# Where sixteen adaLN columns are summed: ten of them moved onto TensorE, into attention and the mixer's boundary

## The chip, the cores and the metric

The kernel runs on one core of one Trainium2 chip. The metric is the device time of one execution in microseconds (us); less is better. Times inside an execution are counted from the start of its profiled span. Engines are named as the profile names them: PE (TensorE), DVE (VectorE), ACT (ScalarE), POOL (GpSimd), SP (the queue that issues most transfers).

## What is computed

Two transformer parts on 256 tokens of width 1024, in float32. The first block is modulated by a condition `c` (adaLN), and the change is about that modulation:

```python
mod = jax.nn.silu(c) @ w_ada[i] + b_ada[i]
shift_m, scale_m, gate_m, shift_f, scale_f, gate_f = jnp.split(mod, 6, axis=-1)
h = modulate(rms_norm(x, g_pre_mix[i]), shift_m, scale_m)
p = h @ w_in[i]
# RWKV-7 mix -> y_a, dilated window attention -> y_b
merged = jax.nn.sigmoid(p_ga) * y_a + jax.nn.sigmoid(p_gb) * y_b
x = x + gate_m[:, None, :] * rms_norm(merged @ w_out[i], g_post_mix[i])
h = modulate(rms_norm(x, g_pre_ffn[i]), shift_f, scale_f)
u, gt = jnp.split(h @ w_ffn_in[i], 2, axis=-1)
x = x + gate_f[:, None, :] * rms_norm((jax.nn.silu(u) * gt) @ w_ffn_out[i], g_post_ffn[i])
```

`mod` has 6144 values. `shift_m` and `scale_m` are needed before the first projection, `gate_m` after the mixer, `shift_f` and `scale_f` ahead of the feed-forward part, `gate_f` at its end. A second part of two layers follows, with its own weights; it takes about three quarters of the time and the change does not touch it.

## The kernel before, in words

**Panels.** All weights come as panels of 1 MB (2048 columns of 128 partitions, 1408 KB for the down projections). SP loads a panel into one of two `land` buffers, ACT rounds it to `w_hi` (L694), DVE makes the remainder `w_lo` (L701), and PE multiplies with both (L719 to L721: high by high, high by low, low by high; 48 matmuls of 256 tokens for a panel). `w_hi` and `w_lo` have two buffers each, so ACT rounds panel i+2 once PE has finished panel i, DVE follows ACT, and SP loads panel i+4 once DVE has finished panel i+2. Every engine has its own program in a fixed order, and semaphores join them.

**adaLN columns.** `w_ada` is 24 "columns" of 1 MB, each giving 2 x 128 values of `mod`. A column is made in one of two ways:
- *by DVE*: `dve_ada` (L791 to L804) multiplies the 1 MB by `silu(c)` in eight pieces and adds them up; two matmuls with one output column each (`pe_ada`, L811, four instructions in the trace) then add over the partitions;
- *by PE alone*: `pe_ada_whole` (L831), 16 matmuls with a 128 x 128 block of the weight as the stationary operand and one column of `silu(c)` moving (32 instructions in the trace).

Eleven columns are loaded at the very start. Columns 0 to 7 are made before the first projection, 1, 3 and 5 of them by PE alone. Columns 8 to 23 ("later" ones) are all made by DVE during block 1's input projection: `dve_split_with_ada` goes through 19 panels (`IN1_EARLY`) and puts one column behind the `w_lo` of 16 of them (`ADA_AFTER`). Three slots hold the column data; SP loads column n+3 in place of column n once DVE has read it (`load_with_ada`, between the loads of `w_in`). PE's two matmuls of each column stand two panels later (`pe_project_with_ada`). At the stage's end DVE makes `mod` and three `fold` vectors (L837, L3268 to L3270), and a `stage_end` lets the engines go on together.

**Stages of block 1 after that.** Attention (`pe_att`) has two head pairs (`hp`). For each: rotation matmuls (L1500), four transposes, one whole `w_in` panel (number 19 or 20) while DVE applies the rotation, two more transposes (L1512) when DVE is done, scores of query block 0 (L1520), transposes of its probabilities (L1533) when DVE has normalised them, scores of query block 1, the product with V (L1541), and the same for query block 1. Then the RWKV stage, the merge (`w_ab`, `w_out` panels), and the boundary to the feed-forward part: a statistic over the output (`pe_stat`, L947), DVE updates `x`, ACT squares it and PE sums the squares (`pe_pre`, L1022, eight tiles through two `sq` buffers), then DVE and ACT make `h_hi` and `h_lo`, and the first `w_gu` panel begins. `pe_pre` is the first call of `pe_ffn`.

```python
def pe_ada_whole(k, pe, n):
    ada_wait(k, pe, n)
    for o in range(2):
        for t in range(KT):
            last = k.nc.tensor.matmul(k.mb[:, 2, n * 2 + o:n * 2 + o + 1], w[:, o, t], k.csil_mean[:, t:t + 1],
                                      start=t == 0, stop=t == KT - 1)
    last.then_inc(k.ada_done, 1)
```

Of the kernel before, what the change touches and what calls it, by code (L numbers as in the profile page):

```python
# [15 lines left out]
ALU = mybir.AluOpType  # L16
# [3 lines left out]
P = 128  # L20
# [32 lines left out]

ADA_FIRST, ADA_MORE = 8, 3
ADA_PRELOADED = ADA_FIRST + ADA_MORE
ADA_LAST = 24 - ADA_PRELOADED
ADA_K = 16
IN1, AB, OUT, GU, DOWN = 27, 4, 4, 22, 8
ADA_LATER = 24 - ADA_FIRST
IN1_LATE = 6  # L60
IN1_ATT = 2
IN1_EARLY = IN1 - IN1_ATT - IN1_LATE
ADA_AFTER = [i * (IN1_EARLY - 2) // (ADA_LATER - 1) for i in range(ADA_LATER)]
assert len(set(ADA_AFTER)) == ADA_LATER
ADA_TENSOR = (1, 3, 5)
ADA_ORDER = (1, 0, 3, 2, 4, 5, 6, 7) + tuple(range(ADA_FIRST, 24))
ADA_VECTOR = tuple(sorted(set(ADA_ORDER) - set(ADA_TENSOR)))
ADA_VECTOR_FIRST = tuple(n for n in ADA_VECTOR if n < ADA_FIRST)
# [529 lines left out]
def ada_summed(n):  # L598

    return ADA_ORDER.index(n) + 3  # L600


def ada_slot(k, j):
    return k.ada_first[:, ADA_FIRST + j % ADA_MORE, :]


def load_with_ada(k, sp, d):

    for i in range(2, IN1):
        if i - 6 in ADA_AFTER:  # L610
            j = ADA_AFTER.index(i - 6)
            if j + ADA_MORE < ADA_LATER:
                n = ADA_FIRST + j
                if n in ADA_TENSOR:
                    sp.wait_ge(k.ada_done, ada_summed(n))
                else:
                    sp.wait_ge(k.ada_products, ADA_VECTOR.index(n) + 1)
                sp.dma_start(ada_slot(k, j), flat(d["w_ada"], ADA_FIRST + j + ADA_MORE)).then_inc(
                    k.ada_landed[j % ADA_MORE], 16)
# [10 lines left out]
def program_sync(k, sp, d):  # L630
    W = slice(META, TOK)
    sp.dma_start(k.vec[:, :], d["vec"]).then_inc(k.vec_loaded, 16)
    sp.dma_start(k.x[:, :, W], d["x"]).then_inc(k.x_loaded, 16)
    for i in range(ADA_PRELOADED):
        if i == ADA_FIRST:
            load(k, sp, 0, None, flat(d["w_in"], 0), IN_K)
            load(k, sp, 1, None, flat(d["w_in"], 1), IN_K)
        sp.dma_start(k.ada_first[:, i, :], flat(d["w_ada"], i)).then_inc(k.ada_first_landed[i], 16)
    load_with_ada(k, sp, d)
    load_section(k, sp, M_AB1, AB, lambda i: flat(d["w_ab"], i), AB_K)  # L640
    load_section(k, sp, M_OUT1, OUT, lambda i: flat(d["w_out"], i), OUT_K)
# [165 lines left out]
def pe_ada(k, pe, n):  # L807
    slot = ADA_VECTOR.index(n) % 2
    pe.wait_ge(k.ada_products, ADA_VECTOR.index(n) + 1)
    for o in range(2):  # L810
        last = k.nc.tensor.matmul(k.mb[:, 2, bass.ds(n * 2 + o, 1)], k.sq_post[:, 2 * slot, o * P:(o + 1) * P],  # L811
                                  k.mean_ones[:, 0:1], start=True, stop=True)
    last.then_inc(k.ada_done, 1)


def ada_wait(k, eng, n):
    if n < ADA_PRELOADED:
        eng.wait_ge(k.ada_first_landed[n], 16)
    else:
        j = n - ADA_FIRST  # L820
        eng.wait_ge(k.ada_landed[j % ADA_MORE], (j // ADA_MORE) * 16)


def pe_ada_whole(k, pe, n):

    src = k.ada_first[:, n, :] if n < ADA_FIRST else ada_slot(k, n - ADA_FIRST)
    w = src.rearrange("p (o t c) -> p o t c", o=2, t=KT)
    ada_wait(k, pe, n)
    for o in range(2):
        for t in range(KT):  # L830
            last = k.nc.tensor.matmul(k.mb[:, 2, n * 2 + o:n * 2 + o + 1], w[:, o, t], k.csil_mean[:, t:t + 1],  # L831
                                      start=t == 0, stop=t == KT - 1)
    last.then_inc(k.ada_done, 1)


def dve_mod(k, dve, first, n):
    k.nc.vector.scalar_tensor_tensor(k.mod[:, first:first + n], k.mb[:, 2, first:first + n], float(D),  # L837
                                     vec(k, "b_ada", first, n=n), ALU.mult, ALU.add)
    dve.drain()


def dve_split_with_ada(k, dve):

    for i in range(IN1_EARLY):
        ahead(split_lo, k, dve, Panel.of(i), "same", IN_K)
        if i in ADA_AFTER:
            j = ADA_AFTER.index(i)
            n = ADA_FIRST + j
            if n in ADA_VECTOR:
                dve.drain()  # L850
                ada_wait(k, dve, n)
                dve_ada(k, dve, n, ada_slot(k, j))


def pe_project_with_ada(k, pe):

    def column(n):
        if n in ADA_TENSOR:
            pe_ada_whole(k, pe, n)
        else:  # L860
            pe_ada(k, pe, n)
    pe_project(k, pe, 0, 1, 2, W1, ready=(k.hl_ready, 0))
    done = 0
    for i in range(1, IN1_EARLY):
        pe_project(k, pe, i, 1, 2, W1)
        while done < ADA_LATER and ADA_AFTER[done] + 2 - (ADA_FIRST + done in ADA_TENSOR) <= i:
            column(ADA_FIRST + done)
            done += 1
    for j in range(done, ADA_LATER):
        column(ADA_FIRST + j)  # L870


def pe_down(k, pe, start, W, first):
# [516 lines left out]

def pe_ffn(k, pe, i, pre, gu, down, W, nxt):
    if i == 0:
        pe_pre(k, pe, pre, W)
        pe_project(k, pe, gu, GU, 2, W, ready=(k.hl_ready, pre * KT))
    else:
        pe_project_z(k, pe, pre - 1, gu, GU, W)
# [1742 lines left out]
def program_tensor(k, pe):  # L3139
# [93 lines left out]
def program_vector(k, dve):  # L3233
# [41 lines left out]
    dve_rwkv_pairs(k, dve)
# [178 lines left out]
```

## Time and profile before

| | us |
|---|---|
| median of 3 runs | 1995.41 (1991.37 to 1995.73) |
| the profiled execution, whole | 1994.97 |
| its span in the profile | 1993.1 |
| PE busy in the span | 1887.6 (95%) |
| DVE busy | 1412.8 (71%) |
| ACT busy | 907.9 (46%) |
| block 1, from the first panel of `w_in` to the first `w_gu` panel | 40.4 to 536.1 |

Durations below come from the profiled execution. In the timeline a row is: start (us), duration (us), engine, line, operation, tiles, count, and in brackets how long the engine had been idle before it and which instruction it waited for. PE's rows overlap, since matmuls are pipelined: a matmul's duration is from issue to result, and the pace is read from one start to the next. The granted clock of PE is given as a share of 2.4 GHz: 1.00 is 2.4 GHz, 0.50 is 1.2 GHz.

### The profile page before, as it was taken

The numbers are of one execution on the slowest core, as the hardware profiler recorded it, in microseconds if no ns is written. First come the engines' busy times: TensorE is split into PE (matmuls) and PEld (weight loads), VectorE is DVE, ScalarE is ACT, GpSimd is POOL, SyncE is SP. The second block draws the span as 40 slices with busy tenths as digits, with TensorE's granted clock in tenths as the row PEclk, the third lists the DMA queues.
The fourth block names the chain that finished last, engine by engine and source line by source line (L and its number), as shares of the span: only waits on it lengthen the run. The fifth ranks groups of instructions, "written<-read, shape, count | busy, mean of one in ns | idle before, by whom it ended". The sixth has DMA issues, their size and how long they took to land.

```text
span 1993.1 us, 36224 instructions
## 1 busy us (share of the span) xinstructions
PE 1887.6 (95%) x14750; PEld 1840.6 (92%) x14750; DVE 1412.8 (71%) x2191; ACT 907.9 (46%) x1345; POOL 96.9 (5%) x164
## 2 busy tenths in 40 slices
PE   7897799998799999999999999999999999999997
PEld 7896788988699999999999999999999999999997
DVE  6997475777766568766776887657775677778764
ACT  3533354443455444444555554435444455555442
POOL 0201012100000000000300000000000110000000
PEclk7998798997899999999999999999999999999998
DMA  8784020003355545553423445543555433454552
GB/s 347 260 308 175 22 85 1 1 1 109 106 180 181 209 146 171 174 193 141 138 99 116 170 151 178 188 179 136 182 177 185 145 117 108 147 190 152 186 210 85
DMA packets 41436, 301.46 MB, mean 151 GB/s; under 512 B 4513, under 2 KB 6705, under 8 KB 7265
## 3 DMA queue, kind: packets, MB, share of 16 engines
q1 hardware_dynamic: 40720, 296.90, 42.3%
q0 software_dynamic: 592, 2.87, 0.4%
q8 instruction: 84, 1.38, 0.3%
q14 instruction: 40, 0.32, 0.0%
HBM read 298.70 MB, written 1.05 MB: 150 GB/s over the span
## 4 chain that ended last, share of the span: by engine, by line
PE 80%; DVE 11%; DVEq 4%; ACT 2%; DMA 2%; issue 1%; POOL 0%; SPq 0%; ACTq 0%; POOLq 0%
PE acc L719 20%; PE acc L721 19%; PE acc L720 19%; DVE w_lo L701 3%; PE acc L741 1%; PE acc L742 1%; PE acc L745 1%; PE mb L719 1%; PE mb L721 1%; PE mb L720 1%; ACT w_hi L694 1%; PE acc L2048 1%; PE mb L2048 1%; DVEq L850 1%; DMA land<-in_w_in 1%
## 5 line engine op out<-in xcount | busy, mean ns | idle before, releaser
L719 PE MATMUL acc<-h_hi,w_hi 128*128 128x272 f32 (+1 forms) x2752 | 794.1, 289 | 22.8 <-DVE w_lo L701 12.5
L721 PE MATMUL acc<-h_hi,w_lo 128*128 128x272 f32 (+1 forms) x2752 | 787.7, 286 | 0.0
L720 PE MATMUL acc<-h_lo,w_hi 128*128 128x272 f32 (+1 forms) x2752 | 786.2, 286 | 0.0
L694 ACT ACTIVATE w_hi<-land 128x2048 fp32r<-128x2048 f32 (+1 forms) x243 | 488.6, 2011 | 440.7 <-PE acc L721 365.8
L701 DVE TENSOR_TENSOR w_lo<-land,w_hi 128x2048 fp32r<-128x2048 f32 (+1 forms) x243 | 586.5, 2413 | 138.6 <-ACT w_hi L694 137.7
L719 PEld LDWEIGHTS acc<-h_hi,w_hi 128*128 128x128 f32 x2752 | 522.1, 190 | 28.4 <-DVE w_lo L701 15.6
L721 PEld LDWEIGHTS acc<-h_hi,w_lo 128*128 128x128 f32 x2752 | 522.1, 190 | 0.0
L720 PEld LDWEIGHTS acc<-h_lo,w_hi 128*128 128x128 f32 x2752 | 521.4, 189 | 0.4 <-issue 0.2
L719 PE MATMUL acc<-a_hi,w_hi 128*128 128x272 f32 (+1 forms) x880 | 251.7, 286 | 0.7 <-DVE w_lo L701 0.5
L720 PE MATMUL acc<-a_lo,w_hi 128*128 128x272 f32 (+1 forms) x880 | 250.4, 284 | 0.0
L721 PE MATMUL acc<-a_hi,w_lo 128*128 128x272 f32 (+1 forms) x880 | 250.2, 284 | 0.0
L719 PEld LDWEIGHTS acc<-a_hi,w_hi 128*128 128x128 f32 x880 | 165.3, 188 | 1.4 <-DVE w_lo L701 0.9
L720 PEld LDWEIGHTS acc<-a_lo,w_hi 128*128 128x128 f32 x880 | 165.9, 189 | 0.0
L721 PEld LDWEIGHTS acc<-a_hi,w_lo 128*128 128x128 f32 x880 | 165.6, 188 | 0.0
L1128 ACT ACTIVATE sq_post<-acc 128x272 f32<-128x272 f32 (+1 forms) x48 | 18.0, 392 | 171.3 <-PE acc L721 171.3
L1292 DVE TENSOR_TENSOR t_ff<-acc,ssum 128x272 f32<-128x272 f32 (+1 forms) x84 | 36.8, 438 | 75.6 <-PE acc L721 74.1
L1153 DVE TENSOR_SCALAR f<-acc,vec 128x272 f32<-128x272 f32 (+1 forms) x40 | 19.9, 497 | 59.8 <-ACT sq_post L1128 58.8
L741 PE MATMUL acc<-h_hi,w_hi 128*128 128x272 f32 (+1 forms) x192 | 52.9, 304 | 2.5 <-ACT h_hi L1183 2.5
L2654 POOL MEMSET sel<- 128x1024 f32 x2 | 1.9, 954 | 1005.0 <-PE acc L745 1005.0
L742 PE MATMUL acc<-h_hi,w_lo 128*128 128x272 f32 (+1 forms) x192 | 50.5, 291 | 0.0
L1267 ACT ACTIVATE sig<-t_ff 128x272 f32<-128x272 f32 (+1 forms) x88 | 36.2, 412 | 19.8 <-DVE t_ff L1292 19.7
L2500 DVE TENSOR_TENSOR in<-acc,ssum 128x272 f32<-128x272 f32 (+1 forms) x56 | 24.0, 428 | 29.2 <-PE acc L721 28.5
(563 smaller groups left out, 2743.6 us busy)
## 6 DMA issues: line engine op xcount, KB each, us to landing
land<-in_w_gu SPq DMA_DIRECT2D x110, 1024.0 KB, 4.8
land<-in_w_in SPq DMA_DIRECT2D x67, 1024.0 KB, 4.8
land<-in_w_down SPq DMA_DIRECT2D x40, 1408.0 KB, 6.0
ada_first<-in_w_ada SPq DMA_DIRECT2D x24, 1024.0 KB, 8.7
land<-in_w_ab SPq DMA_DIRECT2D x12, 1024.0 KB, 4.8
land<-in_w_out SPq DMA_DIRECT2D x12, 1024.0 KB, 4.8
const<-in_const POOLq DMA_DIRECT2D x1, 1134.0 KB, 8.1
x<-in_x SPq DMA_DIRECT2D x1, 1024.0 KB, 5.8
```

The costliest lines, as they stand in the source:

```text
L694: k.nc.scalar.activation(weights_hi(k, p, c), k.land[:, p.par, c], ACT.Copy).then_inc(k.hi_ready, 1)
L701: k.nc.vector.tensor_tensor(weights_lo(k, p, c), k.land[:, p.par, c], weights_hi(k, p, c).bitcast(F32), ALU.subtract).then_inc(k.lo_ready, 1)
L719: mm(out, weights_hi(k, p, c), hi, start=start, stop=False)
L720: mm(out, weights_hi(k, p, c), lo, start=False, stop=False)
L721: return mm(out, weights_lo(k, p, c), hi, start=False, stop=stop)
L741: mm(out, weights_hi(k, p, c), k.h_hi[:, t, W], start=t == 0, stop=False)
L742: mm(out, weights_lo(k, p, c), k.h_hi[:, t, W], start=False, stop=False)
L745: last = mm(out, weights_hi(k, p, c), k.h_lo[:, t, W], start=False, stop=t == KT - 1)
L1267: a(k.sig[:, t % 2, W], k.t_ff[:, t % 2, W], ACT.Sigmoid).then_inc(k.sig_ready, 1)
L1292: v.tensor_tensor(k.t_ff[:, t % 2, W], out_bank(k, p, 0, n), c, ALU.mult).then_inc(k.t1_ready, 1)
L2048: last = mm(bank[:, 1, c * P + lo:c * P + hi], m["x_bd"][:, c, :], m["xr"][:, c, lo:hi], start=True, stop=True)
L2500: k.nc.vector.tensor_tensor(chunk_tile(k, l, c), k.acc[:, 2 + o, 0:W.stop - W.start], k.scale[:, W], ALU.mult).then_inc((k.chunk_free, k.a ...
```

## The change

- Of the 16 later columns only six (8 to 13) stay with DVE in the input projection, behind every third panel. Ten become `pe_ada_whole` on PE.
- Column 14 is made by PE after the last panel of the projection stage. Columns 15 to 19 are made in attention: column 15 after panel 19 (`hp` 0), 16 after the scores of query block 0 (`hp` 0), 17 after the product with V of query block 0 (`hp` 0), 18 after panel 20 (`hp` 1, behind a wait until ACT has copied that panel's result out), 19 after the product with V of query block 0 (`hp` 1). Their results lie in a spare part of an accumulator bank.
- Columns 20 to 23 are made at the boundary after the `w_out` panels: 20 before the statistic, 21 and 22 after it, 23 after `pe_pre`, which moves out of `pe_ffn` into this sequence.
- SP loads columns 17 to 19 one after the other into one slot, each once PE has used the column before, and columns 20 to 23 behind the four `w_out` panels.
- `mod` is computed in three pieces: at the end of the projection, at the end of attention, and behind `dve_pre`. POOL's first load of the second part (`wal`) waits for the last column.

```diff
+ADA_LATER, ADA_ATT, ADA_END = 6, 6, 4
-ADA_AFTER = [i * (IN1_EARLY - 2) // (ADA_LATER - 1) for i in range(ADA_LATER)]
+ADA_AFTER = [3 * i for i in range(ADA_LATER)]
-ADA_TENSOR = (1, 3, 5)
+ADA_FILL = tuple(range(ADA_FIRST + ADA_LATER, 24 - ADA_END))
+ADA_TAIL = tuple(range(24 - ADA_END, 24))
+ADA_TENSOR = (1, 3, 5) + ADA_FILL + ADA_TAIL
...
 def load_with_ada(k, sp, d):
...
         load(k, sp, p.par, p.half, flat(d["w_in"], i), IN_K)
+        again = {IN1_EARLY + 3: (3,), IN1_EARLY + 4: (4, 5)}.get(i, ())
+        for f in again:
+            sp.wait_ge(k.ada_done, ada_summed(ADA_FILL[f - 1]))
+            sp.dma_start(ada_source(k, ADA_FILL[f]), flat(d["w_ada"], ADA_FILL[f])).then_inc(
+                k.ada_landed[ADA_MORE - 1], 16)
...
-    load_section(k, sp, M_OUT1, OUT, lambda i: flat(d["w_out"], i), OUT_K)
+    sp.wait_ge(k.stage, 12)
+    for i in range(OUT):
+        load_section(k, sp, M_OUT1 + i, 1, lambda _: flat(d["w_out"], i), OUT_K)
+        sp.dma_start(ada_source(k, ADA_TAIL[i]), flat(d["w_ada"], ADA_TAIL[i])).then_inc(k.ada_first_landed[ADA_PRELOADED - ADA_END + i], 16)
...
 def pe_project_with_ada(k, pe):
...
+        while done < ADA_LATER and ADA_AFTER[done] + 2 <= i:
+            pe_ada(k, pe, ADA_FIRST + done)
             done += 1
...
+    pe_ada_whole(k, pe, ADA_FILL[0])
...
 def pe_att(k, pe):
...
         pe_project(k, pe, IN1_EARLY + hp, 1, 2, W1)
+        if hp == 1:
+            pe.wait_ge(k.acc_free, Panel.of(IN1_EARLY + hp + 2).count(1))
+        pe_ada_whole(k, pe, ADA_FILL[(1, 4)[hp]])
...
         scores(0)
+        if hp == 0:
+            pe_ada_whole(k, pe, ADA_FILL[2])
...
+            if qb == 1:
+                pe_ada_whole(k, pe, ADA_FILL[(3, 5)[hp]])
...
     pe_project(k, pe, M_OUT1, OUT, 2, W1, ready=(k.yl_ready, 0))
+    pe_ada_whole(k, pe, ADA_TAIL[0])
     pe_stat(k, pe, 0, W1)
+    pe_ada_whole(k, pe, ADA_TAIL[1])
+    pe_ada_whole(k, pe, ADA_TAIL[2])
+    pe_pre(k, pe, 1, W1)
+    pe_ada_whole(k, pe, ADA_TAIL[3])
     pe_ffn(k, pe, 0, 1, M_GU1, M_DOWN1, W1, GU_K)
...
     dve_att(k, dve)
+    dve.wait_ge(k.ada_done, ADA_FIRST + ADA_LATER + ADA_ATT + 2)
+    first, n = 2 * ADA_FILL[1], 2 * (ADA_ATT - 1)
+    dve_mod(k, dve, first, n, k.acc[:, 0, SEQ + first:SEQ + first + n])
+    v.scalar_tensor_tensor(k.fold[:, 2, :], k.mod[:, 32:40], 1.0, vec(k, "g_pre_ffn", n=KT), ALU.add, ALU.mult)
     stage_end(k, dve, 2)
```

## Rows read from the trace of the kernel before

**Rows 1.** Windows: busy us (and count) of PE, PEld, DVE, ACT, POOL; granted clock; DMA share, GB/s.
```profile
47.84:173.65 125.81, 111.61 (x929) 110.51 (x929) 113.96 (x184) 55.30 (x69) 16.26 (x10) 0.99 0.72 268
173.65:242.96 69.31, 51.11 (x289) 45.62 (x289) 39.19 (x87) 22.46 (x48) 5.47 (x8) 0.81 0.20 66
```

**Rows 2.** Timeline of ACT, input projection: one panel's rounding each.
```profile
53.95 1.92 ACT L694 ACTIVATE w_hi<-land 128x2048 fp32r<-128x2048 f32 x1 [2.75 <-PE acc L721]
59.63 1.92 ACT L694 ACTIVATE w_hi<-land 128x2048 fp32r<-128x2048 f32 x1 [2.31 <-PE acc L721]
65.74 1.91 ACT L694 ACTIVATE w_hi<-land 128x2048 fp32r<-128x2048 f32 x1 [2.74 <-PE acc L721]
...
167.48 1.91 ACT L694 ACTIVATE w_hi<-land 128x2048 fp32r<-128x2048 f32 x1 [2.87 <-PE acc L721]
```

**Rows 3.** Timeline of DVE, input projection.
```profile
72.48 2.29 DVE L701 TENSOR_TENSOR w_lo<-land,w_hi 128x2048 fp32r<-128x2048 f32 x1
79.83 2.29 DVE L701 TENSOR_TENSOR w_lo<-land,w_hi 128x2048 fp32r<-128x2048 f32 x1
...
170.69 2.28 DVE L701 TENSOR_TENSOR w_lo<-land,w_hi 128x2048 fp32r<-128x2048 f32 x1
```

**Rows 4.** Timeline of PE in attention: the rows behind waits.
```profile
173.65 4.34 PE L1500 MATMUL mb<-qkv,const 128*128 128x256 f32 x12 [1.80 <-DVEq L560]
...
186.69 0.47 PE L1512 MATMUL mb<-const,vs 128*128 128x128 f32 x2 [2.61 <-DVE kz L1608]
191.80 0.52 PE L1533 MATMUL mb<-const,p_att 128*128 128x128 f32 x3 [2.08 <-DVE p_att L1628]
...
199.49 0.76 PE L1533 MATMUL mb<-const,p_att 128*128 128x128 f32 x5 [2.43 <-DVE p_att L1628]
...
220.21 0.44 PE L1512 MATMUL mb<-const,vs 128*128 128x128 f32 x2 [2.59 <-DVE kz L1608]
...
233.45 0.88 PE L1533 MATMUL mb<-const,p_att 128*128 128x128 f32 x6 [2.27 <-DVE p_att L1628]
```

**Rows 5.** Timeline of PE at the boundary to the feed-forward part.
```profile
520.42 0.70 PE L947 MATMUL mb<-ssum,mean_ones 128*128 128x256 f32 x2 [2.26 <-DVEq L1065]
525.38 4.72 PE L1022 MATMUL mb<-sq,mean_ones 128*128 128x256 f32 x12 [4.26 <-ACT sq L972]
...
536.13 0.55 PE L719 MATMUL acc<-h_hi,w_hi 128*128 128x256 f32 x1 [4.75 <-DVE h_lo L1014]
```

**Rows 6.** Timeline of PE at the start: the columns that PE makes alone.
```profile
14.12 4.84 PE L831 MATMUL mb<-csil_mean,ada_first 128*128 128x1 f32 x32
18.82 0.99 PE L811 MATMUL mb<-mean_ones,sq_post 128*128 128x1 f32 x4
19.67 6.96 PE L831 MATMUL mb<-csil_mean,ada_first 128*128 128x1 f32 x32
26.50 1.84 PE L811 MATMUL mb<-mean_ones,sq_post 128*128 128x1 f32 x8
```

**Rows 7.** Windows over the same stretch, columns as in rows 1.
```profile
16.00:18.00 2.00, 2.00 (x13) 2.00 (x12) 1.93 (x5) 0.00 (x0) 0.00 (x0) 0.57 0.99 410
18.00:36.00 18.00, 18.00 (x85) 17.94 (x85) 13.99 (x34) 3.82 (x2) 0.00 (x0) 0.50 1.01 419
```

**Rows 8.** DMA issues of the whole run: count, KB each, median us to landing.
```profile
land<-in_w_in SPq DMA_DIRECT2D x67, 1024.0 KB, 4.8
```

**Rows 9.** Waits from 48 to 174 us: us in total, times, longest us.
```profile
ACT w_hi L694 <- DMA land<-in_w_in: 16.7, 4, 5.4
```

**Rows 10.** Timeline of ACT: the copy of panel 20's result.
```profile
217.66 0.60 ACT L1562 ACTIVATE gates<-acc 128x512 f32<-128x512 f32 x1 [4.95 <-PE acc L721]
```

**Rows 11.** One window in attention, columns as in rows 1.
```profile
188.00:190.00 2.00, 1.72 (x9) 1.43 (x7) 1.42 (x4) 1.16 (x2) 0.00 (x0) 0.50 0.00 0
```

**Rows 12.** One window at the boundary, columns as in rows 1.
```profile
522.00:528.00 6.00, 2.62 (x6) 1.67 (x6) 5.70 (x12) 1.58 (x4) 0.00 (x0) 0.50 0.00 1
```

**Rows 13.** Timeline of DVE at the boundary.
```profile
530.29 2.23 DVE L701 TENSOR_TENSOR w_lo<-land,w_hi 128x2048 fp32r<-128x2048 f32 x1
```

More of the change, by code:

```diff
@@ L55 @@
 ADA_PRELOADED = ADA_FIRST + ADA_MORE
-ADA_LAST = 24 - ADA_PRELOADED
 ADA_K = 16
 IN1, AB, OUT, GU, DOWN = 27, 4, 4, 22, 8
-ADA_LATER = 24 - ADA_FIRST
+ADA_LATER, ADA_ATT, ADA_END = 6, 6, 4
+assert ADA_FIRST + ADA_LATER + ADA_ATT + ADA_END == 24
 IN1_LATE = 6
@@ L604, in ada_slot, with ada_source, ada_out @@
     return k.ada_first[:, ADA_FIRST + j % ADA_MORE, :]
+def ada_source(k, n):
+    if n < ADA_FIRST:
+        return k.ada_first[:, n, :]
+    if n in ADA_TAIL:
+        return k.ada_first[:, ADA_PRELOADED - ADA_END + ADA_TAIL.index(n), :]
+    return ada_slot(k, min(n - ADA_FIRST, ADA_FILL[2] - ADA_FIRST))
+def ada_out(k, n, o):
+    if n in ADA_FILL[1:]:
+        return k.acc[:, 0, SEQ + n * 2 + o:SEQ + n * 2 + o + 1]
+    return k.mb[:, 2, n * 2 + o:n * 2 + o + 1]
 def load_with_ada(k, sp, d):
@@ L611, in load_with_ada @@
             j = ADA_AFTER.index(i - 6)
[L612 to L619, printed above, removed]
+            n = ADA_FIRST + j
+            sp.wait_ge(k.ada_products, ADA_VECTOR.index(n) + 1)
+            sp.dma_start(ada_slot(k, j), flat(d["w_ada"], n + ADA_MORE)).then_inc(k.ada_landed[j % ADA_MORE], 16)
         p = Panel.of(i)
@@ L810, in pe_ada @@
     for o in range(2):
-        last = k.nc.tensor.matmul(k.mb[:, 2, bass.ds(n * 2 + o, 1)], k.sq_post[:, 2 * slot, o * P:(o + 1) * P],
+        last = k.nc.tensor.matmul(ada_out(k, n, o), k.sq_post[:, 2 * slot, o * P:(o + 1) * P],
                                   k.mean_ones[:, 0:1], start=True, stop=True)
@@ L818, in ada_wait @@
         eng.wait_ge(k.ada_first_landed[n], 16)
+    elif n in ADA_TAIL:
+        eng.wait_ge(k.ada_first_landed[ADA_PRELOADED - ADA_END + ADA_TAIL.index(n)], 32)
+    elif n > ADA_FILL[2]:
+        eng.wait_ge(k.ada_landed[ADA_MORE - 1], (n - ADA_FILL[2] + (ADA_FILL[2] - ADA_FIRST) // ADA_MORE) * 16)
     else:
@@ L824, in pe_ada_whole @@
 def pe_ada_whole(k, pe, n):
-    src = k.ada_first[:, n, :] if n < ADA_FIRST else ada_slot(k, n - ADA_FIRST)
-    w = src.rearrange("p (o t c) -> p o t c", o=2, t=KT)
+    w = ada_source(k, n).rearrange("p (o t c) -> p o t c", o=2, t=KT)
     ada_wait(k, pe, n)
@@ L830, in pe_ada_whole, with dve_mod @@
         for t in range(KT):
-            last = k.nc.tensor.matmul(k.mb[:, 2, n * 2 + o:n * 2 + o + 1], w[:, o, t], k.csil_mean[:, t:t + 1],
+            last = k.nc.tensor.matmul(ada_out(k, n, o), w[:, o, t], k.csil_mean[:, t:t + 1],
                                       start=t == 0, stop=t == KT - 1)
     last.then_inc(k.ada_done, 1)
-def dve_mod(k, dve, first, n):
-    k.nc.vector.scalar_tensor_tensor(k.mod[:, first:first + n], k.mb[:, 2, first:first + n], float(D),
+def dve_mod(k, dve, first, n, sums=None):
+    sums = k.mb[:, 2, first:first + n] if sums is None else sums
+    k.nc.vector.scalar_tensor_tensor(k.mod[:, first:first + n], sums, float(D),
                                      vec(k, "b_ada", first, n=n), ALU.mult, ALU.add)
@@ L848, in dve_split_with_ada @@
             n = ADA_FIRST + j
[L849 to L852, printed above, removed]
+            dve.drain()
+            ada_wait(k, dve, n)
+            dve_ada(k, dve, n, ada_slot(k, j))
 def pe_project_with_ada(k, pe):
[L857 to L861, printed above, removed]
     pe_project(k, pe, 0, 1, 2, W1, ready=(k.hl_ready, 0))
@@ L865, in pe_project_with_ada @@
         pe_project(k, pe, i, 1, 2, W1)
-        while done < ADA_LATER and ADA_AFTER[done] + 2 - (ADA_FIRST + done in ADA_TENSOR) <= i:
-            column(ADA_FIRST + done)
+        while done < ADA_LATER and ADA_AFTER[done] + 2 <= i:
+            pe_ada(k, pe, ADA_FIRST + done)
             done += 1
     for j in range(done, ADA_LATER):
-        column(ADA_FIRST + j)
+        pe_ada(k, pe, ADA_FIRST + j)
+    pe_ada_whole(k, pe, ADA_FILL[0])
 def pe_down(k, pe, start, W, first):
@@ L1392, in pe_ffn @@
     if i == 0:
-        pe_pre(k, pe, pre, W)
         pe_project(k, pe, gu, GU, 2, W, ready=(k.hl_ready, pre * KT))
@@ L2650, in pool_mixer @@
         pool.wait_ge(k.dec_mm, l)
+    else:
+        pool.wait_ge(k.ada_done, 24 + 2)
     pool.dma_start(k.wal[:, :], flat(d["wal"], l)).then_inc(k.dec_in, 16)
@@ L3265, in program_vector @@
     dve_split_with_ada(k, dve)
-    dve.wait_ge(k.ada_done, ADA_PRELOADED + ADA_LAST + 2)
-    dve_mod(k, dve, 16, 32)
+    dve.wait_ge(k.ada_done, ADA_FIRST + ADA_LATER + 1 + 2)
+    dve_mod(k, dve, 16, 2 * (ADA_LATER + 1))
     v.tensor_tensor(k.fold[:, 1, :], k.mod[:, 16:24], vec(k, "g_post_mix", n=KT), ALU.mult)
-    v.scalar_tensor_tensor(k.fold[:, 2, :], k.mod[:, 32:40], 1.0, vec(k, "g_pre_ffn", n=KT), ALU.add, ALU.mult)
-    v.tensor_tensor(k.fold[:, 3, :], k.mod[:, 40:48], vec(k, "g_post_ffn", n=KT), ALU.mult)
     stage_end(k, dve, 1)
     dve_att(k, dve)
+    dve.wait_ge(k.ada_done, ADA_FIRST + ADA_LATER + ADA_ATT + 2)
+    first, n = 2 * ADA_FILL[1], 2 * (ADA_ATT - 1)
+    dve_mod(k, dve, first, n, k.acc[:, 0, SEQ + first:SEQ + first + n])
+    v.scalar_tensor_tensor(k.fold[:, 2, :], k.mod[:, 32:40], 1.0, vec(k, "g_pre_ffn", n=KT), ALU.add, ALU.mult)
     stage_end(k, dve, 2)
@@ L3282, in program_vector @@
     dve_pre(k, dve, 1, W1, lambda t: k.fold[:, 2, t:t + 1], lambda t: k.mod[:, 24 + t:25 + t])
+    dve.wait_ge(k.ada_done, 24 + 2)
+    dve_mod(k, dve, 40, 8)
+    v.tensor_tensor(k.fold[:, 3, :], k.mod[:, 40:48], vec(k, "g_post_ffn", n=KT), ALU.mult)
     dve_ffn(k, dve, 0, M_GU1, M_DOWN1, 1, W1, lambda t: k.fold[:, 3, t:t + 1], GU_K)
```

## The prediction

> **What bounds the kernel now.** I read the page first (PE is busy 95% of the span), then windows to find where it is not, then the timelines of PE, DVE and ACT in those places. The change lies in three stages of block 1, and each has another limit.
>
> *Input projection.* PE is busy 111.6 of 125.8 us at a granted clock of 0.99 [rows 1], so it waits some 14 us there. ACT begins to round a panel when PE has finished the one two before, so the distance of these starts is PE's pace. Undisturbed it is 59.63 - 53.95 = 5.68 us; with the two one-column matmuls of a DVE-made column behind the panel it is 65.74 - 59.63 = 6.11 [rows 2]. DVE, which puts a column behind each remainder, comes round only every 79.83 - 72.48 = 7.35 us [rows 3], of which 2.29 is the remainder and some 5.1 the column. DVE is the bound; the reader is to see 7.35 against 5.68.
>
> *Attention.* PE is busy 51.1 of 69.3 us at a mean clock of 0.81 [rows 1]. The five places where columns go show idle times of 2.61, 2.08, 2.43, 2.59 and 2.27 us [rows 4]. Each ends when DVE finishes (rotation or normalised probabilities), and the chain DVE, PE, ACT, DVE is closed: what PE adds beyond its wait goes straight onto the path.
>
> *Boundary.* Likewise 2.26 us before the statistic, 4.26 before the sums of squares and 4.75 before the first feed-forward panel [rows 5].
>
> **The price of a column on PE.** The start of the program has it. Column 3 takes 26.50 - 19.67 = 6.83 us from its first matmul to what follows; column 1 takes 18.82 - 14.12 = 4.70 [rows 6]. The clock explains the two. From 18 to 36 us PE is busy all 18.00 us with one-column matmuls and the granted clock is 0.50; from 16 to 18 it is 0.57 on average, so it fell at about 16.28 [rows 7]. Column 1 thus had 2.16 us at 2.4 GHz and 2.54 at 1.2 GHz; at 6.83/32 = 0.213 us each the latter holds 12 of its 32 instructions, so the other 20 took 0.108 each. A column costs **3.4 us at 2.4 GHz and 6.8 us at 1.2 GHz**, and the clock fell during such columns and did not come back. Every one of the five attention waits is shorter than the cheaper price.
>
> The Trainium skill, "TensorE: Matmul & The Clock Gate", section "Why this matters for your kernels", advises against idle gaps between bursts of matmuls, since the clock drops in them. By that rule the columns would also keep the clock up. The rows at 18 to 36 us speak against it for these columns. The time by the rule is a rival below.
>
> **Part A, input projection: -15.2 us.** Ten columns of DVE work go; six stay, behind every third panel: on average 2.29 + 5.1/3 = 4.0 us a panel, under PE's 5.68. So PE becomes the bound. From the start at 53.95 [rows 2], which comes behind one column in both versions, there are 17 panels left, 6 of them with two one-column matmuls: 11 x 5.68 + 6 x 6.11 = 99.1, and 0.5 for remainders that come late behind a column: 153.6, where the trace has 167.48. Then the end: rounding 1.91, remainder 2.28, and 173.65 - 172.97 = 0.68 for `mod`, folds and the stage's end [rows 2 to 4], together 4.9, so attention starts at 158.5 instead of 173.65. Before, the last column held the remainder back to 170.69. Column 14 runs on PE meanwhile: 3.4 us fits in the 4.2 before `mod`, 6.8 would add 2.6; it begins right behind dense work at 2.4 GHz, so I take 0. Six column loads stay in SP's queue between the `w_in` loads. A `w_in` load lands 4.8 us after issue [rows 8]; its buffer is free from the end of a remainder, 1.9 + 2.3 us after its rounding began, to the rounding two panels on, 11.4 - 4.2 = 7.2 us, so 4.8 is covered. The other end: four times ACT waited for such a load, 16.7/4 = 4.2 us [rows 9] where its usual wait is 2.7 [rows 2]; 1.5 for each of six is +9. I take 0, since before it happened four times with 13 column loads among them. Bounds of A: -16 to -6.
>
> **Part B, attention: +8.8 us.** Column price less wait, at 2.4 GHz and at 1.2 GHz: column 15: 0.8 or 4.2; column 16: 1.3 or 4.7; column 17: 1.0 or 4.4; column 18: its wait is shortened by the new wait for ACT's copy, 0.60 us after the panel [rows 10], 1.95 left: 1.45 or 4.85; column 19: 1.1 or 4.5. Sums: 5.7 and 22.7. Columns 15 and 18 start right behind a panel at 2.4 GHz: 0.8 and 1.5. Column 16 follows the scores, where the clock was 0.50 [rows 11]: halfway, 3.0. Columns 17 and 19 follow longer dense work: 1.5 and 1.6. Together 8.4. SP waits for column 16 before it loads 17, which lands 4.8 later, just when PE comes to it (191.80 to 199.49 less 2.43 is 5.3 us); behind that wait stand `w_in` loads that wait for DVE anyway. `mod` and one fold at the end of attention cost 0.4, by the 0.68 that the larger set took. Bounds: 6.1 to 23.1.
>
> **Part C, boundary: +9.8 us.** Column 20 before the statistic: 3.4 - 2.26 = 1.1 (at 1.2 GHz 4.6). Columns 21 and 22: the clock is 0.50 from 522 to 528 [rows 12], and column 20 before them does not raise it, so 2 x 6.83 - 4.26 = 9.4 (at 2.4 GHz 2.5). The sums of squares then find all of `x` ready; they took 531.4 - 525.4 = 6.0 us, paced partly by DVE [rows 5], and I leave them at that; of 16 matmuls of 256 columns the rotation's 12 in 4.34 us, mostly at 1.2 GHz [rows 4], make 5.8, and half of that at 2.4 GHz, so -3 to 0. DVE's remainder of the next panel no longer delays the reciprocal behind the sums: it ended at 532.52 [rows 13], 1.1 us after the sums (536.13 - 4.75 = 531.38), of which ACT's root covers a part: -0.7. Column 23: 3.4 against 4.75: 0, since the sums raise the clock (at 1.2 GHz 2.1). `mod` behind `dve_pre` hides behind the first panel, 5.68 us. The loads of columns 20 to 23 lie behind the `w_out` loads, a panel of 5.68 us apart, and are due late. POOL's wait for the last column holds up its loads and zeroing for the second part only, hundreds of us early. Bounds: 0 to +16.
>
> **Sum:** -15.2 + 8.8 + 9.8 = +3.4 on 1994.97. That execution lies 0.44 below the median, so the forecast is 1995.41 + 3.4 = **1998.8 us**: no difference that a measurement of this kernel could tell (0.2%, 4.0 us), if only just; its own range is 1992 to 2000.
>
> **Rivals.**
> *The columns keep the clock up.* All columns cost 3.4: B is 6.1, C is 1.1 + 2.5 - 0.7 - 1 = 1.9, the sum -7.2; and what now runs at 1.2 GHz in attention (a mean of 0.81 over 69.3 us is 26 us at half clock, two thirds of it busy) would gain up to 8: 1980 to 1988 us. For it: attention's dense stretches are near and may carry a column. Against: [rows 7]. Chance 0.16.
>
> *Slower, by the clock in attention.* After a column at 2.4 GHz the clock falls, so that the next ones and the scores between run at 1.2 GHz. Each further column at 1.2 GHz adds 3.4. A gives 15.2 and C takes 9.8, so B may take 5.4 before the kernel is slower at all, and 9.4 before it can be measured: one more column at half clock decides. Two more give 2005.6, all five 2013. For it: clock 0.50 at 188 to 190; against: panels 19 and 20 stand right before two of the columns. Chance 0.32.
>
> *The projection does not become PE-bound*, because `w_in` panels land late: ACT waited 16.7 us for them in the trace, four times [rows 9], and six column loads remain. With A at -6 the time is 1995.4 - 6 + 8.8 + 9.8 = 2008. Against it: seven of thirteen column loads leave this stage. Chance 0.10.
>
> **Numbers.** Forecast 0.42, rivals 0.16, 0.32, 0.10. Faster by over 0.2%: 0.16; within: 0.42; slower: 0.42. The range 1988 to 2009 leaves out the deeper half of the first rival and the end of the second.
>
> **What would show it.** In the profile after: rounding starts 5.7 to 6.1 us apart with PE busy throughout and attention at about 158.5 (A); L831 in attention at 3.4 to 6.8 us with rows behind it that wait for nothing (B; the stage 78 us long instead of 69); columns 21 and 22 together at 13 to 14 us with a clock of 0.50 and 28 us from the last `w_out` panel to the first `w_gu` panel instead of 18 (C). A clock of 1.00 through columns 21 and 22 would prove me wrong, as would ACT waits for `w_in` in the projection.

## The result and the profile after

The changed kernel takes 2001.3 us (median of 14 runs, 1995.47 to 2007.77), the kernel before 1995.57 (14 runs beside them, 1989.98 to 1997.43). The ratio is 1.0035, 95% interval 1.0024 to 1.0046: **slower by 7.0 us** by the ratio (4.8 to 9.2). That is inside the range given and above the forecast of 1998.8; the forecast's case, no difference that could be told, did not come, and the rival "slower, by the clock in attention" did.

The profile of after is of its shortest run, 1995.47 us (span 1993.6). Its first part, busy time and share of the span, has this for PE:

```profile
PE 1922.9 (96%) x15030; PEld 1878.0 (94%) x15030; DVE 1369.6 (69%) x2093; ACT 908.0 (46%) x1345; POOL 100.9 (5%) x164
```

PE is busy 35.3 us more than before (1887.6) in a span 0.5 us longer, and DVE 43.2 less. The stages are told apart by windows. Here and below their columns are those of rows 1: length, busy us (and count) of PE, PEld, DVE, ACT and POOL, granted clock, DMA share, GB/s. The first two stand against [rows 1], the fourth against [rows 12].

```profile
44.00:157.65 113.65, 110.90 (x939) 110.47 (x937) 72.85 (x83) 55.29 (x69) 20.31 (x10) 1.00 0.64 236
157.65:235.26 77.61, 71.06 (x449) 66.79 (x449) 39.43 (x89) 22.46 (x48) 5.47 (x8) 0.78 0.29 100
509.93:539.54 29.61, 29.61 (x145) 26.79 (x146) 15.86 (x30) 7.88 (x16) 0.00 (x0) 0.61 0.22 72
514.62:528.14 13.52, 13.52 (x66) 13.51 (x64) 10.48 (x19) 1.23 (x3) 0.00 (x0) 0.50 0.07 12
```

In the projection PE now waits 2.75 us (113.65 - 110.90) where it waited 14.2. In attention it is busy 71.06 of 77.61 us and at the boundary all the time, and yet the clock is 0.78 and 0.61. The last line is columns 21 and 22: PE works through all 13.52 us, at 1.2 GHz.

The timeline of ACT in the projection answers to [rows 2]; a row is a start, a duration, the instruction, and in brackets the wait before it:

```profile
58.14 1.92 ACT L714 ACTIVATE w_hi<-land 128x2048 fp32r<-128x2048 f32 x1 [2.31 <-PE acc L741]
64.25 1.91 ACT L714 ACTIVATE w_hi<-land 128x2048 fp32r<-128x2048 f32 x1 [2.74 <-PE acc L741]
69.93 1.91 ACT L714 ACTIVATE w_hi<-land 128x2048 fp32r<-128x2048 f32 x1 [2.31 <-PE acc L741]
75.61 1.91 ACT L714 ACTIVATE w_hi<-land 128x2048 fp32r<-128x2048 f32 x1 [2.31 <-PE acc L741]
...
100.39 1.92 ACT L714 ACTIVATE w_hi<-land 128x2048 fp32r<-128x2048 f32 x1 [2.89 <-DMA land<-in_w_in]
...
152.91 1.91 ACT L714 ACTIVATE w_hi<-land 128x2048 fp32r<-128x2048 f32 x1 [3.69 <-PE acc L741]
```

The panels follow each other in 6.11 us (64.25 - 58.14) behind a column and 5.68 without one: PE's pace. The wait for a `w_in` load is 2.89 us where PE's own is 2.31, so it costs little; there is one other in this window, of 3.10 us.

The timeline of PE in attention, the five columns and the row behind each (L854 is L831 of before); the waits they should fill are in [rows 4]. A column's price is read from its start to the next row's:

```profile
168.11 3.72 PE L854 MATMUL acc<-csil_mean,ada_first 128*128 128x1 f32 x32
171.69 0.67 PE L1532 MATMUL mb<-const,vs 128*128 128x128 f32 x2
...
174.71 3.74 PE L854 MATMUL acc<-csil_mean,ada_first 128*128 128x1 f32 x32
178.31 0.87 PE L1557 MATMUL mb<-const,p_att 128*128 128x128 f32 x3
...
184.60 3.63 PE L854 MATMUL acc<-csil_mean,ada_first 128*128 128x1 f32 x32
188.10 1.08 PE L1557 MATMUL mb<-const,p_att 128*128 128x128 f32 x6
...
206.39 4.58 PE L854 MATMUL acc<-csil_mean,ada_first 128*128 128x1 f32 x32 [0.69 <-ACT gates L1586]
210.82 0.67 PE L1532 MATMUL mb<-const,vs 128*128 128x128 f32 x2
...
222.50 3.63 PE L854 MATMUL acc<-csil_mean,ada_first 128*128 128x1 f32 x32
225.99 1.42 PE L1557 MATMUL mb<-const,p_att 128*128 128x128 f32 x6
```

And at the boundary, where they stand between the rows of [rows 5]:

```profile
509.76 4.00 PE L854 MATMUL mb<-csil_mean,ada_first 128*128 128x1 f32 x32
513.63 1.20 PE L965 MATMUL mb<-ssum,mean_ones 128*128 128x256 f32 x2
514.62 13.65 PE L854 MATMUL mb<-csil_mean,ada_first 128*128 128x1 f32 x64
528.14 6.74 PE L1040 MATMUL mb<-sq,mean_ones 128*128 128x256 f32 x16
534.71 4.97 PE L854 MATMUL mb<-csil_mean,ada_first 128*128 128x1 f32 x32
539.54 0.56 PE L739 MATMUL acc<-h_hi,w_hi 128*128 128x256 f32 x1
```

No row here waits any more: PE itself is the path, and 13.52 us of it are two columns that were to fill a wait of 4.26.

### The profile page after: what moved, and what is told of

Same layout as the page of the kernel before. It is cut to its first block, busy times and chain, and to the rows that moved or that the text cites. A ratio compares the mean times of both kernels' runs of the same rounds, so it can differ in the third digit from the quotient of the medians.

```text
span 1993.6 us, 36637 instructions
## 1 busy us (share of the span) xinstructions
PE 1922.9 (96%) x15030; PEld 1878.0 (94%) x15030; DVE 1369.6 (69%) x2093; ACT 908.0 (46%) x1345; POOL 100.9 (5%) x164
## 4 chain that ended last, share of the span: by engine, by line
PE 83%; DVE 8%; ACT 2%; DVEq 2%; DMA 2%; issue 1%; POOL 0%; SPq 0%; ACTq 0%; POOLq 0%
PE acc L739 20%; PE acc L741 20%; PE acc L740 20%; DVE w_lo L721 3%; ACT w_hi L714 1%; PE acc L761 1%; PE mb L739 1%; PE acc L765 1%; PE acc L762 1%; PE mb L741 1%; PE mb L740 1%; PE mb L854 1%; PE acc L2072 1%; PE mb L2072 1%; PE acc L854 1%
## 5 line engine op out<-in xcount | busy, mean ns | idle before, releaser
L1171 DVE TENSOR_SCALAR f<-acc,vec 128x272 f32<-128x272 f32 (+1 forms) x40 | 19.9, 497 | 59.6 <-ACT sq_post L1146 58.7
L1285 ACT ACTIVATE sig<-t_ff 128x272 f32<-128x272 f32 (+1 forms) x88 | 36.2, 412 | 20.1 <-DVE t_ff L1310 20.1
L854 PEld LDWEIGHTS mb<-csil_mean,ada_first 128*128 128x128 f32 x256 | 43.9, 270 | 0.3
```

The source lines that it names most:

```text
L854: last = k.nc.tensor.matmul(ada_out(k, n, o), w[:, o, t], k.csil_mean[:, t:t + 1], start=t == 0, stop=t == KT - 1)
L1285: a(k.sig[:, t % 2, W], k.t_ff[:, t % 2, W], ACT.Sigmoid).then_inc(k.sig_ready, 1)
```

## The experiments

The stages of every profiled execution, from PE's timeline, in us: differences of starts, the last `w_out` matmul by its end ("again" are three more executions of the changed kernel, below called its first, second and third repeat; e1 to e8 as below):

| | before | after | again | e1 | e2 | e3 | e4 | e5 | e6 | e7 | e8 |
|---|---|---|---|---|---|---|---|---|---|---|---|
| first panel to attention | 133.3 | 118.8 | 117.8, 118.0, 117.8 | 117.7 | 120.0 | 118.8 | 118.8 | 120.3 | 118.9 | 132.5 | 120.1 |
| attention | 69.3 | 77.6 | 81.7, 81.6, 81.6 | 68.8 | 79.5 | 66.1 | 66.9 | 66.9 | 77.9 | 71.1 | 67.5 |
| to the last `w_out` matmul | 275.2 | 274.7 | 275.0, 274.9, 278.5 | 275.0 | 274.9 | 275.4 | 278.2 | 277.9 | 274.5 | 274.5 | 274.9 |
| boundary to the first `w_gu` matmul | 18.0 | 29.6 | 28.9, 29.1, 29.4 | 18.3 | 18.3 | 28.8 | 19.9 | 19.9 | 20.1 | 18.0 | 19.1 |
| that execution, whole | 1994.97 | 1995.47 | 2001.19, 1999.24, 2003.75 | 1979.77 | 1990.79 | 1987.45 | 1982.60 | 1985.24 | 1988.63 | 1993.72 | 1978.57 |

### What the three parts are worth: columns cut short

In `pe_ada_whole` the columns named stop after one of their eight blocks each way, 2 matmuls instead of 16; all loads and waits stay. The set is columns 15 to 23 for e1, 20 to 23 for e2, 15 to 19 for e3.

```diff
-        for t in range(KT):
+        for t in range(1 if n in (SET) else KT):
...
-                                      start=t == 0, stop=t == KT - 1)
+                                      start=t == 0, stop=t == KT - 1 or n in (SET))
```

> Columns 15 to 23 are cut to 2 of their 16 matmuls each (their part of the modulation is wrong); loads, waits and places stay, so only the change in the input projection and column 14 act in full. Theory (the three parts add up, A = -15, B = +8, C = +11): about 15 us below the kernel before, near 1981. Rival (the input projection gains less in the runs than in the one profiled execution, and the missing time is there): 5 to 10 us below.

Measured: 1981.64 us, ratio to before 0.9938 (0.9923 to 0.9953), by which it is 12.4 us faster; the windows of attention and boundary:

```profile
157.77:226.61 68.84, 52.03 (x308) 46.38 (x309) 39.32 (x89) 22.46 (x48) 5.46 (x8) 0.83 0.33 112
501.63:519.96 18.33, 9.45 (x33) 6.57 (x34) 15.26 (x28) 7.56 (x15) 0.56 (x1) 0.68 0.32 107
```

Both stages, 68.84 and 18.33 us, are back near their length of before (69.31, 18.0), and the projection keeps its gain. So part A is real and is not taken back by anything but the columns themselves.

> Columns 20 to 23 cut to 2 matmuls each (gate_f is wrong), the attention columns whole. Theory: A + B = -7, near 1988 to 1990. Rival (the columns in attention are what costs, by a clock that stays low in the stages behind them): above 1996.

Measured: 1989.23 us, ratio 0.9977 (0.9965 to 0.9990). Against e1, where attention's columns are cut too, 7.6 us more: part B.

> Columns 15 to 19 cut to 2 matmuls each (parts of gate_m, shift_f, scale_f wrong), the boundary columns whole. Theory: A + C = -4, near 1991 to 1993; the boundary from the last w_out panel to the first w_gu panel 28 to 30 us. Rival (attention is the dear part, the boundary hides its columns): 1983 or less.

Measured: 1991.97 us, ratio 0.9982 (0.9969 to 0.9994). Against e1 10.3 us more: part C. Columns 21 and 22 took 13.65 us here too, so attention's columns have no part in their price. The two together, 17.9, are most of what lies between e1 and the changed kernel (ratios of 1.0035 and 0.9938 to before: 0.0097 x 1995 = 19.4 us). By the intervals of the ratios each of the two is uncertain by some 4 us.

### Which columns: 21 and 22

The same edit with columns 21 and 22 alone.

> The changed kernel with only columns 21 and 22 cut to 2 matmuls each (half of gate_f is wrong). Theory (they alone carry the boundary's cost, since they run at 1.2 GHz behind column 20): the boundary takes 19 to 21 us instead of 29.6 and the time is 8 to 10 us below the changed kernel, 1991 to 1993. Rival (column 20 and 23 matter as much, or the sums of squares go slower): 24 us or more and above 1996.

Measured: 1992.24 us, ratio 0.9999 (0.9987 to 1.0011), by the ratios 7.2 us below the changed kernel, where 8 to 10 were expected. PE at the boundary:

```profile
510.00 3.77 PE L854 MATMUL mb<-csil_mean,ada_first 128*128 128x1 f32 x32
513.64 1.20 PE L965 MATMUL mb<-ssum,mean_ones 128*128 128x256 f32 x2
514.63 1.71 PE L854 MATMUL mb<-csil_mean,ada_first 128*128 128x1 f32 x8
519.09 6.41 PE L1040 MATMUL mb<-sq,mean_ones 128*128 128x256 f32 x16 [2.75 <-ACT sq L990]
525.33 3.63 PE L854 MATMUL mb<-csil_mean,ada_first 128*128 128x1 f32 x32
```

The stumps of the two (8 instructions, 1.71 us, still 0.214 each) leave a wait for ACT again, and the stage is 20.05 us long: 9.6 less. Columns 20 and 23 together thus cost about 2 us over before's 18.0.

### Is it the work or the clock: the same columns with 128 moving columns

The same 16 matmuls, but `silu(c)` is read 128 times over as the moving operand, so that each writes 128 equal results of which one is used. The instructions are as many, the stationary blocks the same.

```diff
-            last = k.nc.tensor.matmul(ada_out(k, n, o), w[:, o, t], k.csil_mean[:, t:t + 1],
+            last = k.nc.tensor.matmul(ada_out(k, n, o, wide), w[:, o, t],
+                                      k.csil_mean[:, t:t + 1].broadcast_to([P, wide]),
...
```

e4 does this for columns 14 to 23 (`wide = 1 if n < ADA_FIRST else 128`).

> As the changed kernel, but each of the 16 matmuls of columns 14 to 23 moves 128 copies of its one column of silu(c), so the work is the same and the result is taken from the first. Theory (one-column matmuls let the clock fall): the granted clock stays at 1.00 through columns 21 and 22, these two take 7 to 8 us instead of 13.5, attention loses some us less, and the time is 8 to 12 us below the changed kernel, near 1990. Rival (the columns are simply longer than the waits and the width has no part in the clock): the clock falls as before and the time is that of the changed kernel or longer, 2001 to 2010.

Measured: **1980.38 us**, ratio to before 0.9927 (0.9908 to 0.9945), faster than both kernels, and as fast as e1, which leaves the columns out. PE's timeline at the places of above, and then windows of attention, the boundary, and the stretch of columns 21 and 22:

```profile
171.64 3.74 PE L855 MATMUL acc<-csil_mean,ada_first 128*128 128x128 f32 x32
...
506.23 0.60 PE L967 MATMUL mb<-ssum,mean_ones 128*128 128x256 f32 x2
506.67 7.31 PE L855 MATMUL mb<-csil_mean,ada_first 128*128 128x128 f32 x64
513.81 4.83 PE L1042 MATMUL mb<-sq,mean_ones 128*128 128x256 f32 x16
518.48 3.73 PE L855 MATMUL mb<-csil_mean,ada_first 128*128 128x128 f32 x32
```

```profile
157.74:224.60 66.86, 59.18 (x448) 55.77 (x449) 39.33 (x89) 22.46 (x48) 5.46 (x8) 0.97 0.34 116
502.83:522.70 19.87, 18.98 (x146) 17.05 (x146) 15.26 (x28) 7.56 (x15) 0.18 (x1) 1.00 0.31 106
506.00:514.00 8.00, 8.00 (x71) 7.95 (x70) 6.32 (x13) 1.23 (x3) 0.00 (x0) 1.00 0.04 14
```

Same instructions, same place, same busy share: the two columns take 7.31 us at 1.00 instead of 13.65 at 0.50. And the statistic before them and the sums of squares behind run at 0.60 and 4.83 instead of 1.20 and 6.74. In attention the clock is 0.97, and the stage is shorter than before's 69.31 though it holds five columns more. By the ratios the kernel is some 21 us below the changed one, about twice the 8 to 12 expected, since the theory gave attention "some us" only: it takes 66.86 us, the changed kernel 77.6 to 81.7.

### The same at the start of the program

e5 makes columns 1, 3 and 5 wide as well (`wide = 128` throughout); e7 is the kernel before with these three wide and nothing else.

> The changed kernel with 128 copies of silu(c) moving in every column that PE makes alone, columns 1, 3 and 5 at the start included. Theory: the clock also stays at 1.00 at the start, the two columns that took 6.8 us take 3.5 to 3.7, DVE's one wait for them goes and the first panel runs at 2.4 GHz; 1 to 3 us less than with columns 14 to 23 alone, 1977 to 1979. Rival (the start is bound by DVE and the loads): the same time, 1980.

> The kernel before, with 128 copies of silu(c) moving in columns 1, 3 and 5, nothing else changed. Theory: the granted clock stays at 1.00 from 16 to 36 us where it was 0.50, and the time falls by 1 to 3 us, near 1993. Rival (the width has no part in the clock, or the gain of the wide version has another cause): clock 0.50 there and 1995.

Measured: e5 1979.58 us, ratio 0.9927 (0.9911 to 0.9943), as e4; e7 1994.67 us, ratio 1.0005 (0.9995 to 1.0015), no difference. The window of [rows 7] in e7, and PE's rows ahead of its first panel:

```profile
18.00:36.00 18.00, 9.98 (x81) 9.54 (x80) 15.49 (x34) 3.82 (x2) 0.14 (x1) 0.92 1.01 419
```

```profile
34.54 1.01 PE L811 MATMUL mb<-mean_ones,sq_post 128*128 128x1 f32 x4 [3.71 <-DVE sq_post L804]
38.79 0.55 PE L719 MATMUL acc<-h_hi,w_hi 128*128 128x256 f32 x1 [3.23 <-DVE h_lo L1015]
```

The same two rows in the first profile of the changed kernel, where columns 1, 3 and 5 are narrow (L831 there is L811 of before):

```profile
34.64 1.01 PE L831 MATMUL mb<-mean_ones,sq_post 128*128 128x1 f32 x4 [1.13 <-DVE sq_post L824]
38.89 0.55 PE L739 MATMUL acc<-h_hi,w_hi 128*128 128x256 f32 x1 [3.24 <-DVE h_lo L1032]
```

The part on the clock held in e7: 0.92 instead of 0.50, and PE busy 9.98 us instead of 18.00. The part on the time, which e5 shared, missed. With the wide columns PE waits 3.71 us for the last column that DVE makes, and with narrow ones still 1.13, so it had time to spare at 1.2 GHz and the first panel starts at the same time. DVE is busy 15.49 of these 18 us and the transfers fill their engines (share 1.01); which of the two sets the pace was not tested. For an engine that waits, a faster clock buys nothing.

The profile of before is an exception: there the clock fell within column 1, which took 4.70 us [rows 6] instead of 3.49 (17.07 - 13.58 in the first profile of the changed kernel), PE came to DVE's last column without a wait, and the first panel started at 40.38. So it was in two other executions, the first repeat (40.41) and e1 (40.03); in the ten others it starts at 38.8 to 39.1.

### Three columns back to DVE

On e5: nine later columns on DVE, behind every second panel; seven on PE, of which one stands behind the projection, four in attention and two at the boundary.

```diff
-ADA_LATER, ADA_ATT, ADA_END = 6, 6, 4
-ADA_AFTER = [3 * i for i in range(ADA_LATER)]
+ADA_LATER, ADA_ATT, ADA_END = 9, 5, 2
+ADA_AFTER = [2 * i for i in range(ADA_LATER)]
...
-            if qb == 1:
-                pe_ada_whole(k, pe, ADA_FILL[(3, 5)[hp]])
+            if qb == 1 and hp == 0:
+                pe_ada_whole(k, pe, ADA_FILL[3])
...
     pe_ada_whole(k, pe, ADA_TAIL[0])
     pe_stat(k, pe, 0, W1)
-    pe_ada_whole(k, pe, ADA_TAIL[1])
-    pe_ada_whole(k, pe, ADA_TAIL[2])
     pe_pre(k, pe, 1, W1)
-    pe_ada_whole(k, pe, ADA_TAIL[3])
+    pe_ada_whole(k, pe, ADA_TAIL[1])
```

> The wide version of all columns with nine later columns on DVE (behind every second panel), one at the projection's end, four in attention, two at the boundary (before the statistic and behind the sums of squares). Theory: the projection stays PE-bound and pays 3 more pairs of one-column matmuls, about 1.3 us, and up to 2 for late remainders; the boundary loses 2 us; together within 2 us of the wide version with six on DVE. Rival (DVE becomes the bound again with nine): 3 to 8 us slower.

Measured: 1978.12 us, ratio 0.9927 (0.9912 to 0.9943): as six on DVE. The projection in windows:

```profile
44.00:160.00 116.00, 113.83 (x963) 113.48 (x962) 84.87 (x113) 56.32 (x71) 21.73 (x11) 1.00 0.69 258
```

PE waits 2.17 us in 116 (116.00 - 113.83), so DVE with nine columns is not the bound again; that rival fell. Columns can go either way here once PE's are wide.

### The changed kernel again

Three more profiled executions, no edit, since the first profile was of the shortest run and four of its five columns in attention took 3.5 to 3.6 us.

> The changed kernel once more, for its profile. Theory (its spread comes from columns that run at 1.2 GHz in attention in some executions): where the execution is longer than the first profiled one (1995.5), attention is longer by as much, 80 to 84 us instead of 77.6, with at least one column between 5 and 6.9 us; the boundary stays at 28 to 30. Rival (the difference lies in stages the change does not touch): attention 77 to 78 whatever the time.

> The same as the run before it, another execution: the time and the length of attention rise and fall together if the theory holds.

> The same as the two runs before it, another execution: the time and the length of attention rise and fall together if the theory holds.

Measured: 2001.19, 1999.24 and 2003.75 us; attention 81.7, 81.6 and 81.6 us in place of 77.6, the boundary 28.9 to 29.4. The first repeat is as its theory had it: column 16 took 6.83 us, and attention is 4.1 us longer where the execution is 5.7 longer. Between the three, time and attention do not rise and fall together, which missed the expectation: the third is 4.5 us longer than the second with attention the same, and 3.6 of these lie between attention and the boundary (278.5 instead of 274.9). PE's timeline in the second repeat, from the scores before column 16 to column 17, and the window of column 16:

```profile
173.11 1.49 PE L1540 MATMUL acc<-kz,qs 128*128 128x128 f32 x6
174.39 6.83 PE L854 MATMUL acc<-csil_mean,ada_first 128*128 128x1 f32 x32
181.07 0.88 PE L1557 MATMUL mb<-const,p_att 128*128 128x128 f32 x3
182.39 2.77 PE L1540 MATMUL mb<-kz,qs 128*128 128x256 f32 x6
...
187.96 3.63 PE L854 MATMUL acc<-csil_mean,ada_first 128*128 128x1 f32 x32
```

```profile
174.39:181.22 6.83, 6.83 (x34) 6.83 (x34) 4.80 (x9) 1.42 (x4) 0.00 (x0) 0.50 0.01 2
```

Column 16 takes 6.83 us at 0.50 in all three, and in e2; in the first profile, and in e6, it took 3.74 and 3.84. What differs in these rows is where the clock fell. Windows of the first profile, the small matmuls between columns 15 and 16 (transposes and scores) and then column 16:

```profile
171.69:174.71 3.02, 3.02 (x15) 3.02 (x16) 0.94 (x3) 1.73 (x3) 0.00 (x0) 0.50 0.00 0
174.71:178.45 3.74, 3.74 (x34) 3.74 (x34) 3.34 (x9) 1.42 (x4) 0.00 (x0) 0.96 0.02 4
```

And of the second repeat, between the same two columns:

```profile
171.69:174.39 2.70, 2.70 (x17) 2.70 (x16) 0.95 (x3) 1.73 (x3) 0.00 (x0) 0.57 0.00 0
```

It fell behind column 15 in both. In the first profile it was at 0.50 from about column 15's end on and came back for column 16; in the second repeat it fell a little later, between the columns (0.57 on the mean), and stayed down through column 16. The other executions go with these two: where column 16 was cheap, in e6, the clock is 0.50 between the columns; where it was dear it is 0.60, 0.58 (first and third repeat) and 0.74 (e2). So the clock's level decides the price, and in these six executions the level goes with where the clock fell before. That the one causes the other is not shown, and what sets the difference from one execution to the next is open.

## Why the prediction was right and wrong

**Part A was right.** Attention starts at 157.65 instead of 173.65, of which 1.5 are the first panel's start (38.89 instead of 40.38). That is column 1's clock, as told above, and not the change: the first repeat of the same kernel starts at 40.41. The stage from there on was 14.5 us shorter in the first profile and 15.3 to 15.5 in the three repeats, where 15.2 were worked out. The steps hold one by one: 5.68 and 6.11 us a panel, PE the bound, column 14 hidden, no dear wait for `w_in`. The rival "the projection does not become PE-bound" fell. By ratios, e1 gives 12.4 (9.4 to 15.4) for A with the stumps of nine columns.

**Part B: the term for column 16 was mis-sized, and the work between the columns was put at nothing.** I took column 16 "halfway" between its ends, 3.0. The first profile put it near its lower end (178.31 - 174.71 - 2.08 = 1.5), all three repeats at its upper one: 181.07 - 174.39 - 2.08 = 4.6 in the second. No execution shows a halfway: the clock is 0.50 through the column or it is back. Columns 15, 17 and 19 cost 0.9 to 1.2 (0.8, 1.5 and 1.6 taken); column 18 cost 0.69 + 4.43 - 2.59 = 2.5 in the first profile and 2.0 in the second repeat (1.5 taken), since it ran partly at half clock. The stage grew by 8.3 us in the first profile, near the forecast (8.8), and by 12.3 to 12.4 in the three repeats. Of the 4.0 between them 181.07 - 174.39 less 178.31 - 174.71 = 3.1 are the column; most of the rest is the rotation (5.00 us instead of 4.35) and the rows from column 16 to column 17 (6.89 instead of 6.29), less 0.3 ahead of column 16.

In the second repeat the five columns make up only 9.8 of the 12.3. For what runs between them the sum had 0.4, for `mod` at the end. Here are the rows from column 16 to column 17 in the second repeat, and then the same work in the kernel before, without the wait of 2.43 us that followed [rows 4]:

```profile
181.07:187.96 6.89, 6.89 (x31) 6.11 (x32) 2.68 (x5) 1.54 (x3) 0.00 (x0) 0.66 0.83 304
```

```profile
191.80:197.06 5.26, 4.99 (x30) 4.26 (x30) 5.09 (x7) 1.20 (x3) 0.00 (x0) 1.00 0.24 58
```

This work takes 1.6 us more, at 0.66 instead of 1.00. While the clock is down, what runs behind a column pays as well.

**Part C was right in its mechanism and 1 to 2 us too small.** Columns 21 and 22 at 1.2 GHz, 13.52 us against a wait of 4.26, are 9.3 where the sum had 9.4, and e6 goes with it (9.6). The stage took 28.9 to 29.6 us instead of the 28 forecast, +10.9 to +11.6. In the first profile column 20 took 3.9 us (3.4 taken), the statistic behind it 1.0 at half clock (0.70 before), and the sums of squares 6.6 instead of 6.0 although all of `x` was ready. From their end to the panel it took 4.83 us where it had been 4.75: column 23 was hidden, but the 0.7 that I took off for DVE's remainder did not come.

**The sum** by the second repeat is -15.3 + 12.3 - 0.3 (the stage between) + 11.1 = +7.8, measured +7.0 (4.8 to 9.2). That they agree so well is luck: the second repeat as a whole is only 4.3 us longer than the profile of before (1999.24 - 1994.97), and the first profile, whose stages add up to +4.9, only 0.5. The difference lies in the first panel's start (1.3 and 1.5 us) and in what comes behind these stages. "One more column at half clock decides" was the rival's condition, with "the scores between" beside it, and that is what three of four executions show; I gave 0.32 to it and 0.42 to a case that stood within 0.6 us of the bound. With the clock already 0.50 near where column 16 was to go [rows 11], its upper end was the value nearest to a row.

**The rival "the columns keep the clock up"** fell as it stood, and e4 shows what it lacked. The Trainium skill, "TensorE: Matmul & The Clock Gate", section "Why this matters for your kernels", advises against idle gaps between bursts of matmuls. Filling the gaps with one-column matmuls did not help here (0.50 with PE busy for all of 13.52 us); filling them with the same matmuls, 128 columns wide, did (1.00 over 8.00 us, PE busy throughout). With them B and C nearly vanish (attention 66.9, boundary 19.9), and the time of 1980.38 is at the edge of the 1980 to 1988 that I had worked out for that rival.

**What stays open.** One is what lets the clock come back for column 16 in some executions and not in others. The other is the stage between attention and boundary, which took 278 us instead of 275 in e4, e5 and the third repeat: in these three PE waits 3.3 to 3.7 us there for POOL's `al_bd` (2.0 to 2.4 in the others), and it takes 14.9 us from the end of that wait to that of the next, where eight of the other ten take 13.2. No kernel was made for that.

## What to carry to other kernels

Before work is moved into an engine's idle time, compare its price there, at the clock of that place, with the wait it should fill: ten columns that PE made in waits of 2 to 5 us cost 3.5 to 6.8 each. A busy PE isn't a fast one: read the granted clock of the window beside the busy share. Where matmuls of a few columns have to run between dense work, try the same with a moving operand read many times over; here that turned a change that lost 7 us into one that gained about 15.

## What the hardware showed that was not expected

- A matmul with 128 moving columns costs nearly what one with a single column does, in these columns, where each matmul brings its own stationary block: 3.73 us against 3.63 for a column's 32 instructions at 2.4 GHz (some 0.11 us each).
- Half the clock, twice the price: 0.21 us an instruction at 1.2 GHz, in column 16 (6.83/32), in columns 21 and 22 (13.65/64) and in the program's start [rows 6] alike.
- Columns 15, 17 and 19 ran at 0.98 to 1.00 and took 3.5 to 3.6 us in all six executions that hold them whole; where the clock fell after them, what follows pays. Column 18 lost the clock on its way (0.80 to 0.95, 3.8 to 4.4 us). Column 16, with only small matmuls between it and column 15, was at half clock in four of the six.
- With wide columns the clock was 0.92 instead of 0.50 at the start, at no gain, because PE waits for DVE there (3.71 us in e7).
